# One head's final context state per core, with the heads in a turned order for each pair of cores

**Profiler page.** The page is one execution under the profiler, slowest core; times in us unless marked ns, Lnnn a source line. Parts: engine busy times, 40 slices in busy tenths (PEclk is TensorE's granted clock), DMA queues, the critical chain, the costliest instruction groups (busy, mean ns, idle before and its releaser), DMA issues.

```text
span 847.7 us, 13321 instructions; the slowest of 8 cores (843.7 to 847.7 us)
## 1 busy us (share of the span) xinstructions
PE 816.6 (96%) x5084; PEld 736.2 (87%) x5084; DVE 415.2 (49%) x704; ACT 277.5 (33%) x403; POOL 77.2 (9%) x80
## 2 busy tenths in 40 slices
PE   3899999999999999999999999999999999999995
PEld 1599999999988888888888888888999999988994
DVE  2566979867432223321432242124434655777773
ACT  1266767674530112111211031013253322333330
POOL 1033533300000000000000000000100000000121
PEclk9699999999999999999999999999999999999997
DMA  8999888656760004100310030003586623476942
GB/s 259 334 255 294 242 220 234 165 139 187 179 173 1 1 1 99 50 1 1 101 50 0 1 100 26 1 1 100 163 276 179 183 78 117 125 190 186 201 150 77
DMA packets 30877, 108.90 MB, mean 128 GB/s; under 512 B 3660, under 2 KB 3916, under 8 KB 30048
## 3 DMA queue, kind: packets, MB, share of 16 engines
q1 hardware_dynamic: 27072, 91.70, 38.5%
q0 software_dynamic: 3744, 16.36, 6.6%
HBM read 97.15 MB, written 10.90 MB: 127 GB/s over the span
## 4 chain that ended last, share of the span: by engine, by line
PE 90%; DMA 4%; DVE 2%; SPq 1%; issue 1%; ACT 1%; POOLq 0%; DVEq 0%; ACTq 0%; POOL 0%
PE blk L883 36%; PE blk L922 28%; PE blk L899 8%; PE side L998 5%; DMA mod_b<-w_mod 2%; PE side L971 2%; DMA wlo_raw<-w_units 2%; PE side L1038 2%; PE side L1036 1%; SPq L480 1%; PE blk L855 1%; PE side L1017 1%; PE side L1096 1%; PE blk L870 1%; PE side L1058 1%
## 5 line engine op out<-in xcount | busy, mean ns | idle before, releaser
L883 PE MATMUL blk<-whi,hrem 128*128 128x512 f32 x896 | 283.1, 392 | 0.0
L883 PEld LDWEIGHTS blk<-whi,hrem 128*128 128x128 f32 x896 | 168.3, 188 | 36.2
L1220 DVE TENSOR_TENSOR wlo<-wlo_raw,whi 128x1024 fp32r<-128x1024 f32 x119 | 152.8, 1304 | 85.9 <-ACT whi L662 83.3
L883 PE MATMUL blk<-wlo,hrem 128*128 128x512 f32 x448 | 174.9, 390 | 0.0
L922 PE MATMUL blk<-hown,whi 128*128 128x272 f32 (+1 forms) x848 | 170.0, 296 | 0.0
L662 ACT ACTIVATE whi<-wlo_raw 128x1024 fp32r<-128x1024 f32 x119 | 123.1, 1052 | 93.6 <-DMA wlo_raw<-w_units 93.5
L922 PEld LDWEIGHTS blk<-hown,whi 128*128 128x128 f32 x848 | 136.5, 188 | 0.2
L1316 DVE SCALAR_TENSOR_TENSOR kslot<-blk,ew,kslot 128x256 fp32r<-128x256 f32 x56 | 27.0, 483 | 213.0 <-ACT vslot L713 213.0
L922 PE MATMUL blk<-hown,wlo 128*128 128x272 f32 (+1 forms) x424 | 127.6, 301 | 0.6 <-DVE stage L1311 0.6
L711 ACT ACTIVATE kslot<-blk,ew 128x256 fp32r<-128x256 f32 x56 | 26.6, 474 | 256.5 <-PE blk L883 241.2
L883 PEld LDWEIGHTS blk<-wlo,hrem 128*128 128x128 f32 x448 | 84.2, 188 | 17.1
(11 more groups left out here) (267 smaller groups left out, 1025.2 us busy)
## 6 DMA issues: line engine op xcount, KB each, us to landing
wlo_raw<-w_units SPq DMA_DIRECT2D x119, 512.0 KB, 5.1
hrem_raw<-x_rem SPq DMA_DIRECT2D x14, 512.0 KB, 8.7
mod_a<-w_mod SPq DMA_DIRECT2D x12, 512.0 KB, 14.6
own_d<-stage SPq DMA_DIRECT2D x20, 272.0 KB, 6.1
wlo_end_raw<-w_units SPq DMA_DIRECT2D x9, 512.0 KB, 6.1
run_state<-state POOLq DMA_DIRECT2D x4, 514.0 KB, 6.6
state_d<-run_state POOLq DMA_DIRECT2D x4, 514.0 KB, 6.1
Sh<-state_d POOLq DMA_DIRECT2D x4, 514.0 KB, 5.4
```

Source lines behind the costliest of these rows:

```text
L883: last = nc.tensor.matmul(b[:, c, :], hrem[l][:, 2 * s.g + c, K, :], w_part(r, n)[:, k * 512:(k + 1) * 512], start=(K == 0 and q == 0), st ...
L1220: nc.vector.tensor_tensor(w_part(1, n), w_raw(n), w_part(0, n).bitcast(F32), ALU.subtract).then_inc(w_split, 1)
```

**Starting point.**

| | before |
|---|---|
| time, median of 3 runs | 849.42 us (848.95 to 852.77) |
| profiled execution: its time, span of the slowest core | 849.35 us, 847.7 us |
| spans of the 8 cores | 843.7 to 847.7 us |
| TensorE products, weight loads busy | 816.6 us (96%), 736.2 us (87%) |
| VectorE, ScalarE, GpSimd busy | 415.2 us (49%), 277.5 us (33%), 77.2 us (9%) |
| DMA | 108.90 MB, mean 128 GB/s |

**Reference program.**

```python
H_A = 4; DH_A = 256; CHUNK = 128        # D_MODEL = 1024, 128 context and 2048 latent tokens
def mlstm_chunked(q, k, v, li, lf, C0, n0, m0, n_chunks):
    ...
    w = bL[..., None] - b + li
    m_loc = jnp.max(w, axis=-1)
    e = jnp.exp(w - m_loc[..., None])
    C_loc = jnp.einsum('bhcs,bhcsv,bhcsk->bhcvk', e, v, k)
    n_loc = jnp.einsum('bhcs,bhcsk->bhck', e, k)
    ...
def mixer_layer(x, mod, C0, n0, m0, n_chunks, ...):
    h = rmsnorm(x, norm_g) * (1 + scale[:, None]) + shift[:, None]
    q, k, v, o, z_a, g_if, u, v_b, z_b, g_a, g_b = split_cols(h @ w_in)
    ...
    h_a, Cn, nn_, mn = mlstm_bidir(heads(q) * (DH_A ** -0.5), heads(k), heads(v), if_pre, C0, n0, m0, n_chunks)
    y_a = jax.nn.sigmoid(o) * h_a * jax.nn.silu(z_a)
    y_b = u * spatial_gate(v_b, g_sgu, w_s, b_s, n_chunks) * jax.nn.silu(z_b)
    merged = jax.nn.sigmoid(g_a) * (y_a @ w_proj_a) + jax.nn.sigmoid(g_b) * (y_b @ w_proj_b)
    return x + gate[:, None] * (merged @ w_out), Cn, nn_, mn
```

**Change tried.** The hooks `ckeys` and `cstate` are left for the first head in the core's order only, and the state output shrinks to one head. The host lays the columns of the head-wise weights (`q`, `kT`, `v`, `o`, `z`), the rows of `w_proj_a`, the gate columns and biases, and the cached states in an order that begins with head `core // 2`. The two cores of a pair share one such order. The host takes the states of cores 0, 2, 4 and 6.

```diff
@@ HOOKS @@
-        (8, "turn", 3), (8, "ckeys", 0), (9, "cstate", 0), (10, "ckeys", 1), (10, "gate", 0), (11, "cstate", 1),
-        (12, "ckeys", 2), (14, "cstate", 2), (15, "ckeys", 3), (16, "cstate", 3)]:
+        (8, "turn", 3), (8, "ckeys", 0), (9, "cstate", 0), (10, "gate", 0)]:
...
-    state_out = result("state_out", [H, P, 2, HT, DE])
+    state_out = result("state_out", [P, 2, HT, DE])
...
-                    pool.wait_ge(cst_copied, h + 1)
-                    pool.dma_start(state_out[h], Sh[h % 2][:, :, :, :]).then_inc(cst_stored[h % 2], 16)
+                    if h == 0:
+                        pool.wait_ge(cst_copied, 1)
+                        pool.dma_start(state_out, Sh[0][:, :, :, :]).then_inc(cst_stored, 16)
...
-                for s in range(2):
-                    pool.wait_ge(cst_stored[s], 16 * H // 2)
+                pool.wait_ge(cst_stored, 16)
...
                     elif name == "cstate":
-                        if arg >= 2:
-                            dve.wait_ge(cst_stored[arg % 2], 16)
...
+def head_order(core):
+
+    return [(core // 2 + h) % H for h in range(H)]
+
+
+def by_head(w, lo, axis, order):
+
+    at = lo + (np.array(order)[:, None] * DH + np.arange(DH)).ravel()
+    return np.take(w, at, axis=axis)
...
+def lay_units(w_ada, w_in, w_pa, w_pb, w_out, order):
+    mine = {k: by_head(w_in, lo, 1, order) for k, lo in (("q", Q0), ("kT", K0), ("v", V0), ("o", O0), ("z", Z0))}
+    mine["pa"] = by_head(w_pa, 0, 0, order)
...
+        order = head_order(core)
+        if core % 2 == 0:
+            units = {"w_units": lay_units(f(w_ada)[0], f(w_in)[0], f(w_proj_a)[0], f(w_proj_b)[0], f(w_out)[0], order)}
...
-    states = np.asarray(got[0]["state_out"]).transpose(2, 0, 3, 1, 4).reshape(2, H, DH, DE)
+    states = np.stack([np.asarray(got[2 * h]["state_out"]) for h in range(H)]).transpose(2, 0, 3, 1, 4).reshape(2, H, DH, DE)
```

More of the change, by code:

```diff
@@ L344, in build @@
         kec_made, cst_copied, m_stored = sem("kec_made"), sem("cst_copied"), sem("m_stored")
-        cst_stored = [sem(f"cst_stored{s}") for s in range(2)]
+        cst_stored = sem("cst_stored")
         yb32, yb_hi, yb_made, ya32, ya_hi, ya_made, mg32, mg_hi, mg_made = (
@@ L1739, in tiles @@
     return w[:, lo:lo + n].reshape(KT, P, n).transpose(1, 0, 2)
-def lay_units(w_ada, w_in, w_pa, w_pb, w_out):
-    source = {"q": (w_in, Q0), "o": (w_in, O0), "u": (w_in, U0), "ga": (w_in, GA0), "gb": (w_in, GB0), "kT": (w_in, K0),
-              "v": (w_in, V0), "vb": (w_in, VB0), "zb": (w_in, ZB0), "z": (w_in, Z0), "pa": (w_pa, 0), "pb": (w_pb, 0), "out": (w_out, 0)}
+def head_order(core):
[6 more added lines that the diff above has]
+    mine["pa"] = by_head(w_pa, 0, 0, order)
+    source = {"u": (w_in, U0), "ga": (w_in, GA0), "gb": (w_in, GB0), "vb": (w_in, VB0), "zb": (w_in, ZB0), "pb": (w_pb, 0), "out": (w_out, 0)}
+    source.update({k: (w, 0) for k, w in mine.items()})
     out = np.empty((UNITS, P, UNIT), np.float32)
@@ L1751, in lay_units @@
         elif s.kind == "kv":
-            t = np.concatenate([tiles(w_in, K0 + s.j * DH, DH), tiles(w_in, V0 + s.j * DH, DH)], axis=2)
+            t = np.concatenate([tiles(mine["kT"], s.j * DH, DH), tiles(mine["v"], s.j * DH, DH)], axis=2)
         else:
@@ L1810 @@
     xp, xs = f(x_prompt)[0], f(x_sample)[0]
-    units = lay_units(f(w_ada)[0], f(w_in)[0], f(w_proj_a)[0], f(w_proj_b)[0], f(w_out)[0])
     shared = {
-        "w_units": units,
         "w_mod": lay_mod(f(w_ada)[0]),
-        "w_if": np.ascontiguousarray(tiles(f(w_in)[0], IF0, N_IF)),
         "x_ctx": feature_major(xp),
@@ L1826 @@
     st = np.concatenate([sC, f(state_n)[0, 0][..., None]], axis=3).reshape(2, H, HT, P, DE)
-    shared["state0"] = np.ascontiguousarray(st.transpose(1, 3, 0, 2, 4))
-    vectors = {"b_if": rows(f(b_if)[0]), "m0": rows(f(state_m)[0, 0]), "b_ada": mod_columns(column(f(b_ada)[0])), "norm_g": column(f(norm_g)[0]),
+    state0 = st.transpose(1, 3, 0, 2, 4)
+    vectors = {"b_ada": mod_columns(column(f(b_ada)[0])), "norm_g": column(f(norm_g)[0]),
                "g_sgu": column(f(g_sgu)[0]), "norm_f": column(norm_f)}
-    in_maps = []
+    in_maps, units = [], {}
     for core in range(CORES):
+        order = head_order(core)
+        if core % 2 == 0:
+            units = {"w_units": lay_units(f(w_ada)[0], f(w_in)[0], f(w_proj_a)[0], f(w_proj_b)[0], f(w_out)[0], order)}
+        if_cols = f(w_in)[0][:, IF0:IF0 + N_IF].reshape(D, 2, 2, H)[:, :, :, order].reshape(D, N_IF)
         o0 = core * OWN
@@ L1834 @@
         other = np.concatenate([xs[:o0], xs[o0 + OWN:]], axis=0)
-        every = {**masks(core), **vectors}
+        every = {**masks(core), **vectors, "b_if": rows(f(b_if)[0][:, :, order]), "m0": rows(f(state_m)[0, 0][:, order])}
         wc = f(w_s)[0][:, core * CTXO:(core + 1) * CTXO, :]
@@ L1839 @@
         in_maps.append({
-            **shared,
+            **shared, **units,
+            "w_if": np.ascontiguousarray(tiles(if_cols, 0, N_IF)),
+            "state0": np.ascontiguousarray(state0[order]),
             "x_own": feature_major(own),
```

**Predicted.** TensorE was taken to set the pace late in the kernel, except around 790 to 810 us, where DMA engines are busy. Three heads' work gave 849.4 - 5.9 = 843.5 us; predicted 843.4 us, range 840.5 to 846.5.

**After the run.** The edit saved 0.68% of the run time.

The changed kernel takes 844.91 us (844.47 to 845.14, 6 runs). Its time is 0.9932 of the kernel before, with a 95% interval of 0.9921 to 0.9942. That is 5.8 us of 849.42 (4.9 to 6.7). The two medians themselves lie 4.5 us apart; three further executions of the kernel before took 849.89, 850.21 and 910.74 us. The last of these is a slow one, in which the cores of one die show a lower granted clock, and every ratio here leaves such executions out. The profiled execution took 845.01 us, with a span of 843.4 us on its slowest core, which is core 6 as before.

A forecast was written before the change was run, and what follows sets the result against it.

The forecast's parts named there:

- The sum, 5.9 us off, 843.4 us forecast: In TensorE's late projection chain, three heads' outer products and transposes go: 3 x (1.73 + 0.22) = 5.9 us.
- VectorE's and the stores' work sets no end: Late projections: VectorE is busy 15 us of 20, DMA share 0.31 after 810 us; removing their work does not set the end.
- The turned order changes only data: Turning the heads changes only which head's data each core holds; shapes, counts and bytes read stay.
- The strongest way to a slower kernel: Weights laid out per core pair load slower; 17 us of weight landing grows 11 us, about 855 us; slower: 0.04.
- What is given back between 790 and 810 us: Earlier weight requests (1.95 us) and one store less (2.4 us of queues) taken as even; otherwise 2 us of 5.9 lost.
- a 1.2 us wait: Around 790 to 810 us, TensorE waits once for a split that hangs on a weight landing; taken as kept.

The follow-up runs named there:

- run 48: Not a run label: "run" is a verb here; the projections run 48 products of 272 columns in 6.05 us.

**Why the prediction was right.**

The main cause: TensorE's transposes and outer products of three heads stood in line between projections that keep TensorE busy, and they are gone. Each head cost 1.73 us of outer products and 0.22 us of transposes in the chain that ended last, so three cost 5.9 us. The stretch that holds them (from the last head's scores to the first sums of the final norm) fell from 87.2 to 81.2 us in the mean of the eight cores, 6.0 us. With only the turned order of heads put into the kernel before, it took 86.3 us, so the work itself shows as 5.1 us of the 6.0. The other 0.9 us came with the order or with the scatter between executions. The whole kernel went to 0.9932 of its time (0.9921 to 0.9942), 5.8 us less; the medians, 849.42 and 844.91 us, lie 4.5 us apart.

- **The sum, 5.9 us off, 843.4 us forecast: right.** It took 844.91 us, inside 840.5 to 846.5 and 1.5 us above the forecast. (The sum as written, 849.4 - 5.9, gives 843.5.) With TensorE's work left out alone, and every copy and store of four heads still made, the kernel took 844.19 us, a ratio of 0.9943 (0.9922 to 0.9964), where it had taken 849.31 us with all work and the same order. With TensorE's work kept and three heads' scalings, copies and stores gone, it took 848.19 us, a ratio of 0.999 (0.9976 to 1.0003). That the change of the stretch, 6.0 us, meets the sum so closely is in part luck: at the same order it is 5.1 us for 5.85 us of work.
- **VectorE's and the stores' work sets no end: right within the noise.** The run with only TensorE's work of three heads kept bounds their worth at 0.24% (2 us), the turned order included; the stretch took 85.9 us, 0.4 us less than with all of the work and the same order. With the three stores of 514 KB alone gone the ratio was 1.0016 (0.998 to 1.0051), and the stretch took 86.4 us for 86.3 us with the stores.
- **The turned order changes only data: right as far as measured.** With the order alone the kernel took 849.31 us, a ratio of 0.9988 (0.9966 to 1.001). The strongest way to a slower kernel, weights coming slower from their new layout, did not happen: the median landing of a 512 KB unit was 5.1 us before, and 4.5 us both after and with the order alone. Whether the order itself is worth a few tenths of a per cent stays open.
- **What is given back between 790 and 810 us: near nothing against the kernel before, but not for the reason forecast.** The forecast set weights asked for 2 us earlier against 2.4 us of queue time that one store less frees, and took a 1.2 us wait as kept. In the mean of the cores TensorE's waits from 744 to 832 us (those of the final norm left out) came to 2.0 us before and 1.8 us after. But the 1.2 us wait, on the low part of the merged product, was not kept: waits of this kind fell from 0.7 to 0.25 us in that mean, while those on weight splits rose from 0.4 to 0.8 us. With the turned order alone all waits came to 1.3 us. So at the same order the change added 0.5 us of waits, and 0.8 us of the 5.85 us of work does not show in the stretch. Nor did the freed queues pay for it. With the three stores alone gone, the DMA share from 790 to 810 us fell from 0.85 to 0.63 in the mean of the cores, and no time was won. One reading, not tested by itself, is that the weights had some slack ahead of TensorE, which asked for them about 2 us sooner and mostly still found them there. The slack is not large: with TensorE's work gone and the copies kept, the waits on weight splits were 1.2 to 2.1 us on every core, for 0.4 us with all work and the same order. Why the order alone had shorter waits than the kernel before stays open.

Why these few products weigh so much is seen in their rows. The eight instructions of one head (four outer products of 128 x 128 by 128 x 257 in plain float32) take 1.73 us, 1.68 ns a column of a product. The projections beside them, whose operands are in the rounded float32 type, run 48 products of 272 columns in 6.05 us, 0.46 ns a column: 3.6 times less. The Trainium skill, page "FP8 and Floating Point Precision", section "TensorE Precision Notes", says that true FP32 takes four passes through the array. The trace comes near that in cost, 3.6 times, and does not show the passes themselves.

**What to carry to other kernels.**

When an engine runs back to back, work on it that every core repeats is worth nearly its full length in the chain, however well it is tucked between other steps (here 5.1 us of 5.85 us at the same order of heads). Find what only one core's output needs, and give each core a share by turning the order of the data, so that the program stays one. Price it by the pieces of the chain, not by the listed duration of one instruction times their number. Look at stages, not at the whole span, to tell such a gain from the scatter of the start: here 6.0 us of an 87 us stage. Put a change of layout that comes along into a run of its own: here it showed that 0.9 us of the 6.0 may not be the work's.

**What the runs showed of the hardware that was not expected.**

- **The listed duration of one product misprices products that follow each other closely.** One outer-product instruction is listed at 380 ns, and eight would be 3.0 us; the chain has the eight in 1.73 us, 216 ns each. The busy time in which overlaps are counted once does price them: it is 7.7 us for the outer products of four heads and 1.9 us for those of one. TensorE's busy sum over the whole execution fell by only 816.6 - 812.0 = 4.6 us, since the stretches ahead of the stage differ: between 400 us and the start of the stage core 6 was busy for 347.5 us before and 349.6 us after, and in the first 100 us for 82.77 and 82.09 us. The Trainium skill, page "Perfetto Trace Analysis", section "Identifying the Most-Contended Engine", says that matmul busy share is not a good measure of how close a kernel is to roofline, because pipelined instructions look smaller in the trace. These rows do not judge the distance to roofline; in them single instructions look longer than the time that they add, and their ends are modelled.
- **In this execution the core that ended last was behind before the changed part began.** In the profiled execution after, core 6 began the fourth head's last scores at 749.6 us and ended last, with a span of 843.4 us; core 0 began them at 745.7 us and had a span of 839.1 us. The stretch behind is of about one length on both (82.2 and 81.5 us). Core 6 got through 606 products in its first 100 us, the fewest of the eight cores, and core 0 through 633. Core 6:

```profile
0.00:100.00 100.00, 82.09 (x606) 70.80 (x607) 56.48 (x84) 43.89 (x52) 25.21 (x24) 0.90 0.89 278
```

and core 0 of the same execution:

```profile
0.00:100.00 100.00, 82.50 (x633) 70.88 (x634) 59.70 (x87) 47.79 (x57) 28.12 (x26) 0.95 0.93 286
```

The granted clock of these 100 us also differs, 0.90 and 0.95, but it does not tell which core ends last. With TensorE's work of three heads alone kept, and with it alone gone, the last core had 1.00 there and still only 618 and 610 products. What holds such a core back stays open. The time of the slowest core after thus holds 3.9 us, against core 0, that arose ahead of the stage; in the kernel before, the cores began those scores between 745.5 and 747.8 us.
